# Modulation in the first projection's stage, norm 1 and projection joined: a two-layer diffusion transformer on one core

## What was changed

A new stage `front` takes the place of modulation, norm 1 and projection. In layer 0 it first makes 2048 of the 6144 columns, those of norm 1, with whole products; the other eight slices of layer 0 and all twelve of layer 1 are made inside the projection, one slice after about every twentieth part of its work. Such a slice is eight products of 32 stationary columns (two rows and thirty of zeros) that go to four column groups of the array, four inner slices side by side in one PSUM bank; a product with the constant `pick` adds the four. The columns pass through DRAM and are turned at the end of the stage. Norm 1's groups are turned among the first feature products, and in layer 1 the stage's biases and first panels are asked for ahead of the stage's start. Routing keeps its top-k and no modulation; the down weights of its first expert are asked for there, and no longer in the experts' stage.

```diff
+        "heads": s // DH == t // DH, "pick": s % 32 == np.arange(2)[None],
...
+        FRONT = [(0, 2), (2, 4), (6, 4)]
+        FM_SEQ = [2, 3, 0, 1, 4, 5, 6, 7, 8, 9]
+        MODS = [(0, n) for n in range(4, 12)] + [(1, n) for n in range(12)]
+        FIRST = [(0, 2), (2, 2), (4, 2), (6, 1), (7, 1)]
...
+            fm = [(n, g) for g in range(3) for n in FM_SEQ[:2] if g or not few(n)] + \
+                 [(n, g) for n in FM_SEQ[2:] for g in range(3) if g or not few(n)]
...
+            cost = [run_of[g][1] for n, g in fm] + [c1 - c0 for n, j, c0, c1 in tm]
+            upto = np.cumsum(cost)
+            head = int(upto[5])
+            at_mod = [int(np.searchsorted(upto, head + (c + 0.3) * (upto[-1] - head) / (len(MODS) + 0.6))) for c in range(len(MODS))] if l == 0 else []
+            after = {m: c for c, m in enumerate(at_mod)}
...
+            def load_mod(e, c):
+                ml, n = MODS[c]
+                w = a["ada_w"][ml].rearrange("(k p) n -> p k n", p=P)
+                if c:
+                    e.wait_ge(S("ada_mm"), 4 + c)
+                else:
+                    e.wait_ge(S("norm_ss"), g0 + 3)
+                    e.wait_ge(S("ada_row"), 4)
+                for h in range(2):
+                    e.dma_start(halves[h], w[:, 4 * h:4 * h + 4, n * 512:(n + 1) * 512]).then_inc(S(f"ada_w{h}"), 16)
+                if c:
+                    e.wait_ge(S("ada_row"), 4 + c)
+                if c == early:
+                    e.wait_ge(S("fm_mm"), fb + len(fm))
+                e.dma_start(aux(c)[2][0:2, :], a["ada_b"][ml, n * 512:(n + 1) * 512].partition_broadcast(2)).then_inc(S("ada_b"), 16)
...
+            def before(e):
+                biases(e)
+                for q in range(2):
+                    load_f(e, q)
...
+                    for i, (k, n) in enumerate(FIRST):
+                        e.dma_start(first[:, k:k + n, :], w[:, k:k + n, 0:2048]).then_inc(S(f"ada_w{i}"), 16)
+                        if i == 2:
+                            load_x(e, 0)
...
+                for g in range(1 - l, 3):
+                    load_x(e, g)
+                if l == 0:
+                    before(e)
+                for n in range(2):
+                    load_t(e, n)
+                q, t, c, st = 2, 2, 0, 0
+                for m in range(len(fm) + len(tm) + 2):
+                    if m == 4 and l == 0:
+                        load_mod(e, 0)
+                        c = 1
+                    if m - 2 in after:
+                        store_mod(e, after[m - 2])
+                        st += 1
+                    if q < nf and made_f[FM_SEQ[q - 2]] == m + 1:
+                        load_f(e, q)
+                        q += 1
+                    if t < nt and made_t[t - 2] + len(fm) == m + 1:
+                        load_t(e, t)
+                        t += 1
+                    if m in after and c < len(MODS):
+                        load_mod(e, c)
+                        c += 1
...
+                squares(0)
+                if l:
+                    squares(1)
+                e.wait_ge(S("ada_t"), 2 if l == 0 else 4)
+                evac(e, 0, 0)
+                if l == 0:
+                    squares(1)
+                evac(e, 1, 0)
+                squares(2)
+                e.wait_ge(S("b_in"), 16 * (nf + nt) * (l + 1))
+                for m in range(2):
+                    feature(m)
+                evac(e, 2, 0)
+                for m in range(2, len(fm)):
+                    feature(m)
+                    summed(m)
...
+                def added(m):
+                    if m in after:
+                        c = after[m]
+                        e.wait_ge(S("ada_sum"), c + 1)
+                        e.wait_ge(S("ada_b"), 16 * (5 + c + 1))
+                        if c:
+                            e.wait_ge(S("mod_out"), 16 * c)
+                        _, row, bias = aux(c)
+                        e.tensor_tensor(row[0:2, :], ps[0:2, 7, :], bias[0:2, :], ALU.add).then_inc(S("ada_row"), 1)
...
+                def partial(m):
+                    if m in after:
+                        c = after[m]
+                        if c:
+                            e.wait_ge(S("ada_row"), 4 + c)
+                        for h in range(2):
+                            e.wait_ge(S(f"ada_w{h}"), 16 * (c + 2))
+                            for k in range(4):
+                                mm = e.matmul(ps[32 * k:32 * k + 32, 7, :], cT[:, 4 * h + k, :], halves[h][:, k, :], start=h == 0, stop=h == 1,
+                                              skip_group_check=True, tile_position=(0, 32 * k))
+                        mm.then_inc(S("ada_mm"), 1)
+                    if m - 1 in after:
+                        c = after[m - 1]
+                        e.wait_ge(S("ada_cp"), c + 1)
+                        e.matmul(ps[0:2, 7, :], K("pick"), aux(c)[0], start=True, stop=True).then_inc(S("ada_sum"), 1)
+                if l == 0:
+                    e.wait_ge(S("c_silu"), 2)
+                    for i, (k0, nk) in enumerate(FIRST):
+                        e.wait_ge(S(f"ada_w{i}"), 16)
+                        for k in range(k0, k0 + nk):
+                            for n in range(4):
+                                mm = e.matmul(ps[0:2, n, :], cT[:, k, 0:2], first[:, k, 512 * n:512 * n + 512], start=k == 0, stop=k == KD - 1)
+                                if k == KD - 1:
+                                    mm.then_inc(S("ada_mm"), 1)
+                    turn(0, range(4))
+                    e.wait_ge(S("ada_row"), 4)
+                    for m in range(16):
+                        mm = e.transpose(ps[:, 0, 2 * m:2 * m + 2], row0[0:2, m * P:(m + 1) * P], ident[0:2, 0:2])
+                    mm.then_inc(S("ada_t"), 1)
+                    e.wait_ge(S("ada_t"), 2)
+                    turn(0, range(4, KD))
+                else:
+                    turn(0, range(KD))
+                if l == 0:
+                    feature(0)
+                turn(1, range(KD))
+                for m in range(1 - l, 3 - l):
+                    feature(m)
+                turn(2, range(KD))
...
+                for m in range(3 - l, len(fm)):
+                    feature(m)
+                    partial(m)
...
-            if l == 0:
-                def room(e):
-                    e.wait_ge(S("rt_l"), nb + len(toks))
-                def between(e, n):
...
-                if l == 0:
-                    ada_sp(e)
-                else:
-                    for h in range(2):
-                        load_up(e, l, 0, h, False)
-                    for h in range(2):
-                        load_down(e, l, 0, h, False)
+                for h in range(2):
+                    load_up(e, l, 0, h, False)
+                for h in range(2):
+                    load_down(e, l, 0, h, False)
...
-                if l == 0:
-                    ada_pe(e)
...
+                if name == "sync" and st.get("before"):
+                    st["before"](e)
...
-            ada(l)
-            norm(l, 0)
-            proj(l)
+            front(l)
```

More of the change, by code:

```diff
@@ L106, in build @@
         modd = nc.dram_tensor("modd", (DEPTH * 2, 6 * D), F32, kind="Internal").ap()
-        ar = sb("arena", [P, 48608])
+        ar = sb("arena", [P, 49696])
         cst = sb("cst", [P, sum(w for _, w in CC.values())])
-        modT = sb("modT", [P, 2, 48])
+        modT = sb("modT", [P, 2 * 96])
         AB = sb("AB", [P, 2, 2, 2, KD])
-        gcol = sb("gcol", [P, 2, KD])
+        gcol = sb("gcol", [P, 4, KD])
         ss = sb("ss", [P, 4 * NJ])
@@ L224, in scales @@
[L224 to L250, removed]
@@ L253, in build, with x_load, scales @@
-        norm_groups = [0]
+        XIN = [0, 0, 0]
+        def x_load(i):
+            XIN[i] += 16
+            return XIN[i]
+        modulation = [modT[:, 96 * l:96 * l + 96].rearrange("p (s m) -> p s m", s=2) for l in range(DEPTH)]
+        def scales(e, l, n):
+            for s in range(2):
+                o = 3 * n * KD
+                dve.did(e.scalar_tensor_tensor(AB[:, n, s, 0, :], modulation[l][:, s, o + KD:o + 2 * KD], 1.0, gcol[:, 2 * l + n, :], ALU.add, ALU.mult))
+                dve.did(e.tensor_copy(AB[:, n, s, 1, :], modulation[l][:, s, o:o + KD]))
+            dve.settle(e)
@@ new lines, in build @@
+        norm_groups = [0]
+        TM = V(10240, (NJ, TMW))
+        LATENTS = ((TM_CQ, 256), (TM_CKV, 128))
+        cs, cr = (latent[:, 2 * NJ * n:2 * NJ * (n + 1)].rearrange("p (c j) -> p c j", c=2) for n in range(2))
+        QKR = V(24800, (4, T))
+        HQ = V(29920, (2, T))
+        ZF = V(32480, (4, T))
+        FRONT = [(0, 2), (2, 4), (6, 4)]
+        FM_SEQ = [2, 3, 0, 1, 4, 5, 6, 7, 8, 9]
+        MODS = [(0, n) for n in range(4, 12)] + [(1, n) for n in range(12)]
+        FIRST = [(0, 2), (2, 2), (4, 2), (6, 1), (7, 1)]
@@ new lines, in front, with few, aux, tview @@
+        def front(l):
+            hT = V(0, (KD, T))
+            X = V(10240, (NJ, D))
```

(260 more changed lines are left out.)

134 lines of the change are left out of this document (1 added, 133 removed).

## What the kernel has to compute

```python
# D = 1024, 1024 latent + 256 context tokens, DEPTH = 2
for layer in range(DEPTH):
    mod = jnp.split(jax.nn.silu(c) @ ada_w[layer] + ada_b[layer], 6, axis=-1)      # ada_w[layer]: 1024 x 6144
    sh1, sc1, g1, sh2, sc2, g2 = [m[:, None, :] for m in mod]
    csh1, csc1, cg1, csh2, csc2, cg2 = jnp.split(jax.nn.silu(c_ctx) @ ada_w[layer] + ada_b[layer], 6, axis=-1)
    hl = _rms(x, norm1_g[layer]) * (1.0 + sc1) + sh1
    hc = _rms(ctx, norm1_g[layer]) * (1.0 + csc1) + csh1
    y_ctx, y_lat = _token_mixers(hc, hl, rope, lb_all[layer], p, need_ctx)         # begins with h @ w_in + b_in, w_in: 1024 x 2736
    x = x + g1 * y_lat
    x = x + g2 * _expert_choice_ffn(_rms(x, norm2_g[layer]) * (1.0 + sc2) + sh2, router_w[layer], ...)
    ...                                                                            # the same for ctx in layer 0
```

## The kernel as it stood

| | |
|---|---|
| median of 3 runs | 5005.95 us (5004.37 to 5007.75) |
| the profiled execution | 5004.99 us, span 5003.2 us |
| busy in the span | PE 84%, DVE 31%, ACT 21%, POOL 12% |
| 16.5 to 114.0 us (modulation of layer 0) | PE busy 88.96 us of 97.50, granted clock 1.00, DMA 234 GB/s |
| 114.0 to 160.0 us (norm 1 of layer 0) | PE busy 15.68 us of 46.00, DVE 15.77, ACT 20.09 |
| 160.0 to 174.5 us (start of projection) | PE busy 0.00 us of 14.50 |
| 174.5 to 545 us (projection of layer 0) | PE busy without a pause, DMA 38 and then 20 GB/s |
| 1724 to 1829 us (routing of layer 0) | PE busy 80.62 us of 105.00, DVE 57.52, DMA 274 GB/s |
| 2816.6 to 2830.3 us (start of projection, layer 1) | PE idle, 14.62 us until the first weights |

### Its profile

How to read it: one execution, slowest core, us unless ns; L and a number is a source line. 1 busy time by engine, 2 the same in 40 slices (tenths; PEclk the granted TensorE clock), 3 DMA queues, 4 the chain that set the end, 5 groups by cost and what they waited for, 6 DMA issues and landing times. The chain is left out here.

```text
span 5003.2 us, 53885 instructions
## 1 busy us (share of the span) xinstructions
PE 4205.2 (84%) x21864; PEld 2980.6 (60%) x21864; DVE 1567.6 (31%) x3075; ACT 1032.8 (21%) x2084; POOL 622.4 (12%) x709
## 2 busy tenths in 40 slices
PE   7799677779979669999999599657688984699998
PEld 1468567646654239999999358557455542344444
DVE  0101566555541421111111101566555514311110
ACT  0200112156640201111111100121356611000000
POOL 1000225410000010001000000226300000000000
PEclk9899755679999889999999799755799997899999
DMA  6111000000011567777775211000000024589896
GB/s 238 48 34 31 2 2 1 12 1 1 1 51 72 189 225 253 250 253 237 250 241 176 70 43 31 2 2 1 12 1 1 1 93 185 178 312 319 312 313 218
DMA packets 310550, 582.82 MB, mean 116 GB/s; under 512 B 29416, under 2 KB 64232, under 8 KB 310376
## 3 DMA queue, kind: packets, MB, share of 16 engines
q1 hardware_dynamic: 299632, 542.76, 30.9%
q0 software_dynamic: 10752, 37.75, 3.5%
HBM read 542.64 MB, written 37.85 MB: 116 GB/s over the span
## 5 line engine op out<-in xcount | busy, mean ns | idle before, releaser
L1874 PE MATMUL ps<-arena 128*128 128x160 f32 x4096 | 561.2, 300 | 3.7 <-DVE arena L1967 3.7
L1874 PEld LDWEIGHTS ps<-arena 128*128 128x128 f32 x4096 | 558.9, 191 | 4.0 <-issue 3.8
L1910 PE MATMUL ps<-arena 128*128 128x512 f32 x1024 | 444.7, 595 | 2.9 <-DVE arena L1967 2.9
L1513 PE MATMUL ps<-arena 96*128 96x512 f32 (+1 forms) x800 | 337.6, 559 | 50.3 <-ACT arena L1263 47.8
L414 PE MATMUL ps<-arena 128*128 128x256 f32 (+3 forms) x1856 | 379.4, 368 | 0.0
L414 PEld LDWEIGHTS ps<-arena 128*128 128x128 f32 x1856 | 335.6, 192 | 43.8
L406 PE MATMUL ps<-arena 128*128 128x512 f32 (+1 forms) x896 | 334.1, 536 | 29.2 <-DMA arena<-in_w_in 29.2
L1910 PEld LDWEIGHTS ps<-arena 128*128 128x128 f32 x1024 | 195.4, 191 | 249.3 <-issue 249.3
L1263 ACT ACTIVATE arena<-ps,small 128x512 f32<-128x512 f32 (+1 forms) x400 | 275.8, 696 | 318.5 <-DVE small L1432 303.7
L1116 PE MATMUL ps<-arena 64*128 64x64 f32 (+1 forms) x2160 | 222.1, 397 | 126.1 <-POOL arena L884 97.4
L1116 PEld LDWEIGHTS ps<-arena 64*128 64x128 f32 x2160 | 217.0, 308 | 131.6 <-issue 106.1
(11 more groups left out here) (301 smaller groups left out, 4733.3 us busy)
## 6 DMA issues: line engine op xcount, KB each, us to landing
arena<-in_ex_w_gate SPq DMA_DIRECT2D x64, 2048.0 KB, 7.8
arena<-in_ex_w_up SPq DMA_DIRECT2D x64, 2048.0 KB, 12.8
arena<-in_ex_w_down SPq DMA_DIRECT2D x64, 2048.0 KB, 9.7
arena<-in_ada_w SPq DMA_DIRECT2D x24, 2048.0 KB, 8.2
arena<-in_w_in SPq DMA_DIRECT2D x20, 512.0 KB, 5.6
arena<-in_w_out SPq DMA_DIRECT2D x2, 4096.0 KB, 12.9
arena<-xres SPq DMA_DIRECT2D x4, 2048.0 KB, 8.6
xnd<-arena SPq DMA_DIRECT2D x4, 2048.0 KB, 6.6
```

What stands on the lines that cost most here:

```text
L1513: e.matmul(ps[:, k, 0:w], QT[q_no(j) % 2][0:DQK, h, :], KT[0:DQK, h, 512 * k:512 * k + w], start=True, stop=True)\
L1874: mm = e.matmul(ps[:, 3 + f % 3, 256 * n:256 * n + tw], w[:, k, f * P:(f + 1) * P], XT[:, k, 0:tw], start=k == 0, stop=k == KD - 1)
L1910: mm = e.matmul(ps[:, 2 + 2 * h + n, :], XT[:, k, 0:P], w[:, k, 512 * h:512 * h + 512], start=k == 0, stop=k == KD - 1)
```

## Timing with the edit

The edit saved 2.8% of the run time.

The changed kernel took 4869.35 us, the median of 4 runs (4868.02 to 4872.39), against 5006.85 us (5004.37 to 5014.78) for the kernel before: a ratio of 0.9724, 95% interval 0.9707 to 0.974. The profiled execution took 4868.02 us, its span is 4866.2 us, 137.0 us less than before.

The account below looks back on a forecast made before the run. Where the change acts, TensorE or a stage's start was taken to set the end. The terms 50 - 3 + 15 + 22 + 2 = 86 us less gave 4920 us, range 4890 to 4985 us.

Parts of the forecast that it names:

- Routing: Layer 0's routing loses VectorE's 51.19 us wait for TensorE, still at layer 1's modulation after the top-k: 50 us less.
- A colder TensorE at the experts' start: At the experts' start after routing, TensorE, now idle through the top-k, may give back 3 us.
- Layer 0's front: Start to projection end in layer 0: first feature product near 72 us, end near 530 us, some 15 us earlier.
- The loads: Layer 0's start: 8.4 MB of modulation weights and 5.2 MB of tokens at 234 GB/s; first feature product near 72 us.
- The turning: Layer 0's front: 15 us of turning, which stood before the projection until now, added after the first feature product.
- The pauses: Layer 0's front: some 5 us of TensorE pauses added after the first feature product.
- The slices: Twenty modulation slices in layer 0's projection, about 3.3 us each with loads and drains: 66 us.
- Layer 1's front: Early biases and panels remove a 14.6 us wait, features between turnings hide more: 22 us saved, about 2 for one stage fewer.
- The strongest way to the other side: Column groups not side by side in float32: slice 7.8 us, twenty give 90 us back, 5015 us; slower given 0.06.

## Review

### Why the prediction was right about the direction and wrong about the size

The main cause of the measured 137 us: 20 of the 24 modulation slices went to a place where they cost TensorE only 3.2 us each, and 64 us in all, where each had cost it about 7 us and had held up either layer 0's start or routing. What makes them cheap is that the four column groups of the array work at once. With all eight products of a slice in one column group, the rest unchanged, the kernel took 4976.8 us, 107 us more, and the 16 instructions of a slice took 6.98 us and not 1.86 us. The whole change would then have saved only some 28 us, about what layer 1's front gives by itself: the new stage of layer 0 would end at 600 us for 546 us, 54 us later than before, and that eats up the 49 us of routing and 3 us behind it. The step of the forecast that failed is in layer 0's front: the first feature product was put at 72 us and began at 53.8 us.

- **Routing, forecast 50 us less: right.** TensorE's modulation stood in its queue ahead of routing's last transposes, and VectorE had been done with the top-k for 51.19 us. The stage became 49.2 us shorter. With layer 1's modulation taken out of the old kernel's routing, and the first expert's weights all asked for there, the time fell by 53.7 us, 49.6 us of them in this stage.
- **A colder TensorE at the experts' start, forecast 3 us back: wrong sign, small.** After an idle time of 69.81 us the first expert product began 3.1 us sooner after routing than before, because the gathered tokens came after a wait of 8.92 us and not 12.33 us; why they came sooner was not run by itself, but the expert's down weights no longer load beside them. The 256 products of the first expert took 36.6 us at a granted clock of 0.95, and 37.1 us at 0.94 before. The longer idling cost nothing that shows, for TensorE had waited ahead of these products before as well: in the 21 to 24 us ahead of them the granted clock was 0.50 now and 0.60 before.
- **Layer 0's front, forecast 15 us less, measured 48: this is the step that failed.** Its mechanism was right, and three terms of its sum were mis-sized. The loads, the largest: I took the 234 GB/s of the old modulation stretch as what the DMA engines can do, and so put the first feature product at 72 us. It began at 53.8 us, 18 us earlier, because the engines moved 363 GB/s while the first modulation products ran. The old rate came with a TensorE that was busy 88.96 of 97.50 us and freed the two panels at its own pace; the DMA share of 0.68 in that row said that the engines had room. With the new loads cut into rows of 2 KB, like the old ones, the rate was still 348 GB/s and the time the same, 4869.17 us. The turning: 15 us were added behind the first feature product, but only two of the three groups stand there and they took 7.0 us, 8 us less; they run at a granted clock of 1.00, where the old norm stage, with TensorE busy 15.68 of 46.00 us, had 0.56. The pauses: 0.6 us behind the first feature product and not 5 us. These three are 30.6 us too much. The slices were right: 3.3 us each were forecast and 3.2 us measured, 2.8 us in their own rows and 0.4 us in the full products around them, so the allowance for loads and drains was needed; 20 of them are 64 us for 66 us. The slow first feature product (5.95 us for 16 instructions that later take 3.7 us, at a granted clock of 0.63) is no loss against the old kernel, whose projection began at 0.65. With the 370.6 us of the projection's own products as before, these terms give 53.8 + 370.6 + 7.0 + 0.6 + 64 = 496.0 us as the end of the projection, and it ended at 496.5 us.
- **Layer 1's front, forecast 22 us and 2 us less, measured 29.6: near in size, wrong in what it credited.** The forecast gave 14.6 us of it to asking for biases and panels before the stage begins. With these asked for inside the stage, behind the tokens, the kernel took 4869.02 us, no slower. The gain is from the joining: the first feature product comes 26.3 us after the load of tokens and not 58.5 us, 32.2 us sooner. Of this, by the rows of both traces, 14.6 us are the wait for the first weights, which before were asked for only when the norm stage had ended, and 15.5 us are the third group of tokens, for which the first feature product no longer waits. That group's turning now stands behind it, with a pause of 2.55 us and 3.55 us of work, and the products of the stage took 3.4 us less in all (339.4 us busy for 342.8 us). Part of the 3.4 us is the clock: the old products began after 14.62 us of idling at a granted 0.80 in their first 10 us, the new ones at 1.00. Hence 29.6 us and not 32.
- **The strongest way to the other side, that the column groups would not work side by side in float32, did not come.** The kernel with all eight products in one group shows what it would have made: 4976.8 us, and not the 5015 us that the prediction gave for it. The loss was larger than forecast, 107 us for 90 us, but the rest of the change had more to gain.

The Trainium skill, TensorE: Matmul & The Clock Gate, section "Part 3: Packing small matmuls — row/col tiling", says that matmuls in different tiles of the array run concurrently, and gives 2.38 times for three column tiles. The trace agrees on the concurrency and shows 3.75 times for four (6.98 over 1.86 us). The Trainium skill, DMA: Bandwidth & Descriptors, section "Specifications", puts one core's share of the memory near 358 GB/s, half of what a stack gives to two cores. The trace shows 363 and 348 GB/s while the loads of the start were asked for without waiting for TensorE, the first a little above that figure; here the measured rates decide.

Left open: 4.4 us that went from stretches behind layer 1's projection, which the change does not touch; single executions of the kernel before differ by up to 13 us (5001.36 to 5014.78 us).

### What to carry to other kernels

A transfer rate read from a stage may be only what the stage asked for when the DMA share beside it is well below 1 (0.68 with 234 GB/s here, 0.98 with 363 GB/s); before a rate is used to time a stage that asks for all at once, look at who released the buffers. Products with few stationary columns can be put four side by side in the column groups, at about a quarter of their cost, but in a stage where TensorE has no pause nothing of it is hidden: with the adding product and the change to and from full products a slice cost 3.2 us for about 7 us. Moving work into such a stage gains only if it gets cheaper there; with one column group the move itself would have gained nothing here. When two changes each remove the same wait, take one of them back alone before crediting either.

### What the runs showed of the hardware

- Four float32 products of 128 x 32 by 512 columns, one to each column group, ran at once: 16 instructions in 1.86 us, and 6.98 us with one group. The record of a single instruction is 592 to 593 ns in both, so the mean of one does not show it; only the distance to the next work does.
- Where TensorE changes between full 128 x 128 products and the narrow ones, each run of full products takes about 0.2 us longer: 3.66 us for 3.46 us with 16 of them, 14.01 us for 13.84 us with 64.
- Loads of 2 KB rows and of 8 KB rows moved nearly the same, 348 and 363 GB/s, when enough was asked for.
- SyncE's issues themselves are slower behind many bytes already asked for: six issues of bias loads took 13.78 us behind the weights and tokens of layer 0's start and 2.72 us in the kernel before, the ten after them 7.86 us and 4.71 us. Behind the three loads of layer 1's tokens they took 6.91 and 7.45 us.
